# The pool layer of a two-layer decoder trunk: opening by quarters, output weights in other units of memory, and another place for the shared expert's products

### What does this kernel compute?

```python
for i in range(DEPTH):                       # DEPTH = 2
    mod = (silu(c) @ ada_w[i] + ada_b[i])[:, None, :]
    sh1, sc1, g1, sh2, sc2, g2 = split(mod, 6, axis=-1)
    hm = x * (1.0 + sc1) + sh1
    y = multiscale_pool_mixer(hm, ...) if i % 2 == 0 else dilated_attention_mixer(hm, ...)
    x = layer_norm(ALPHA * x + (1.0 + g1) * y, ln1_g[i], ln1_b[i])
    hf = x * (1.0 + sc2) + sh2
    y = moe_ffn(hf, ...)                     # router, 64 experts, shared expert
    x = layer_norm(ALPHA * x + (1.0 + g2) * y, ln2_g[i], ln2_b[i])

def multiscale_pool_mixer(h, w_in, w_grp, ch_scale, w_out):
    u = h @ w_in                             # 256x1024 by 1024x1024
    z = window means of u (2, 4, 8, 16 tokens) minus u
    y = (z by group @ w_grp) * ch_scale
    return y @ w_out                         # 256x1024 by 1024x1024
```

### What does the change do?

The slices 0 to 3 are replaced by quarters. Each of the four quarters brings 1 MB of scale weights, 1 MB of shift weights and 1 MB of w_in; it covers two of the eight blocks of 128 features. TensorE multiplies the four scale quarters and the first two shift quarters, VectorE the last two shift quarters. x and the constants are loaded ahead of them. w_out goes to units 0 to 3, so that the shared expert's weights and expert 2 no longer wait for it, and experts 0 and 1 do instead. In the first layer the shared expert's products take their places from the second layer: half of tile 0's first product ahead of tile 1's transposes, the rest around the router. The transposes of tile 0 move between the halves of the output product, and the modulation slices 9 to 11 are taken at other points.

```diff
-ON_PE = (0, 1, 2, 3, 10, 11, 12, 13, 14, 15)
+ON_PE = (10, 11, 12, 13, 14, 15)
+QUARTERS = 4
+QCOL = D // QUARTERS
...
-        ada_place = [0, 2, 4, 6, "S", 0, 2, 4, 6, "S", "X", "S", 0, 2, 4, 6] + ["S"] * 8
+        ada_place = [None] * 4 + ["S", 4, 6, 8, 10, "S", "X", "S", 0, 2, 4, 6] + ["S"] * 8
...
+        def quarter_w(i, q):
+
+            return units((0, 1, 4, 5)[q] + 2 * i, 1).rearrange("p (k n) -> p k n", k=KD)
+
+        def quarter_sums(i, q):
+
+            return acc[:, i, q % 2 * QCOL:(q % 2 + 1) * QCOL]
+
+        w_in = units(8, 4).rearrange("p (k n) -> p k n", k=KD)
+        w_out = units(0, 4).rearrange("p (k n) -> p k n", k=KD)
...
-            load_ada(0)
             sp.dma_start(x[:, :, :], a["x"][0].rearrange("(t p) d -> p t d", p=P)).then_inc(x_in, 16)
             sp.dma_start(cst[:, :], a["consts"]).then_inc(const_in, 16)
-            load_ada(1)
-            sp.dma_start(units(8, 2), a["pool_w_in"][0]).then_inc(win_in[0], 16)
-            load_ada(2)
-            load_ada(3)
-            sp.dma_start(units(10, 2), a["pool_w_in"][1]).then_inc(win_in[1], 16)
+            for q in range(QUARTERS):
+                rows = slice(q % 2 * UNIT, (q % 2 + 1) * UNIT)
+                for i, kind in enumerate((SC1, SH1)):
+                    sp.dma_start(quarter_w(i, q), a["ada_w"][0, SOURCE[kind], q // 2][:, rows].rearrange("p (k n) -> p k n", k=KD)).then_inc(quarter_in[i][q], 16)
+                sp.dma_start(units(8 + q, 1), a["pool_w_in"][q // 2][:, rows]).then_inc(win_in[q], 16)
             sp.dma_start(bands[:, :, :, :], a["bands"].rearrange("p (t g n) -> p t g n", t=TT, g=4)).then_inc(wgrp_in, 16)
             sp.dma_start(w_grp[:, :, :, :], a["pool_w_grp"].rearrange("p (g a f) -> p g a f", g=4, a=2)).then_inc(wgrp_in, 16)
             load_ada(4)
-            sp.wait_ge(ada_mm, 1)
+            sp.wait_ge(scale_mm, 4)
             load_ada(5)
-            sp.wait_ge(ada_mm, 2)
+            sp.wait_ge(shift_acc, 2)
             load_ada(6)
-            sp.wait_ge(first_u, 1)
-            sp.dma_start(units(8, 2), a["pool_w_out"][0]).then_inc(wout_in[0], 16)
-            sp.wait_ge(ada_mm, 3)
+            for i in range(2):
+                sp.dma_start(units(2 * i, 2), a["pool_w_out"][i]).then_inc(wout_in[i], 16)
+            sp.wait_ge(u_mm, 4)
             load_ada(7)
-            sp.wait_ge(u_mm, 4)
-            sp.dma_start(units(10, 2), a["pool_w_out"][1]).then_inc(wout_in[1], 16)
-            sp.wait_ge(ada_mm, 4)
             load_ada(8)
             sp.wait_ge(ada_acc, 1)
             load_ada(9)
-            sp.wait_ge(y1_mm, KD // 2)
-            load_ada(10)
 
             def shared(L):
 
@@ -532,14 +539,17 @@
                 def load_dn(e, s):
                     sp.dma_start(dn_w(s), dn_all[:, e]).then_inc(lo.dn_in[s], 16)
 
-                for e in range(3):
-                    if L == 0:
-                        sp.wait_ge(ada_acc, (3, 4, 5)[e])
-                        if e == 2:
-                            sp.wait_ge(ada_acc, 6)
-                            load_ada(11)
-                            sp.wait_ge(y_ready, 2 * TT)
-                            shared(0)
+                if L == 0:
+                    sp.wait_ge(ada_acc, 5)
+                    shared(0)
+                    sp.wait_ge(y1_mm, KD // 2)
+                    load_ada(10)
+                    load_gu(2, 2)
+                    load_dn(2, 2)
+                    sp.wait_ge(ada_acc, 6)
+                    load_ada(11)
+                    sp.wait_ge(y_ready, 2 * TT)
+                for e in range(3 if L else 2):
...
-            ada_copy(0)
-            ada_copy(1)
-            for half in range(2):
-                act.wait_ge(sum_read, 2 * half + 2)
-                modulated(0, 0, half, 4)
-                if half == 0:
-                    ada_copy(2)
-                    ada_copy(3)
+            for q in range(QUARTERS):
+                act.wait_ge(scale_mm, q + 1)
+                if q >= 2:
+                    act.wait_ge(sum_mm, q - 1)
+                copy(quarter_sums(0, q), PS[:, 6, 0:QCOL]).then_inc(quarter_copied, 1)
+                if q < 2:
+                    act.wait_ge(shift_mm, q + 1)
+                    copy(quarter_sums(1, q), PS[:, 6, QCOL:2 * QCOL]).then_inc(quarter_copied, 1)
+                act.wait_ge(sum_read, q + 1)
+                act.wait_ge(hT_mm, q + 1)
+                for k in (2 * q, 2 * q + 1):
+                    last = nc.scalar.activation(hT[:, k, 0:P], PS[:, 0, k % 2 * P:(k % 2 + 1) * P], ACT.Identity,
+                                                bias=shiftc[:, 0, k:k + 1], scale=scale[:, 0, k:k + 1])
+                last.then_inc((hq_act, hT_act)[q % 2], 1)
...
-            for half in range(2):
-                for n in (2 * half, 2 * half + 1):
-                    ada_final(n)
-                dve.wait_ge(sum_read, 2 * half + 2)
-                modulated(0, 1, half, 4)
-            gemv(4)
-            gemv(5)
-            gemv(6)
+            for q in range(QUARTERS):
+                if q >= 2:
+                    dve.wait_ge(quarter_in[1][q], 16)
+                    dve.wait_ge(sum_mm, q - 1)
+                    for k in range(KD):
+                        w = quarter_w(1, q)[:, k, :]
+                        if k == 0:
+                            last = V.tensor_scalar(quarter_sums(1, q), w, csil[:, 0:1], None, ALU.mult)
+                        else:
+                            last = V.scalar_tensor_tensor(quarter_sums(1, q), w, csil[:, k:k + 1], quarter_sums(1, q), ALU.mult, ALU.add)
+                        if k == KD - 1:
+                            last.then_inc(shift_acc, 1)
+                        else:
+                            step(last)
+                            step.settle()
+                ks = slice(2 * q, 2 * q + 2)
+                dve.wait_ge(sum_mm, q + 1)
+                step(V.scalar_tensor_tensor(scale[:, 0, ks], PS[:, 7, 0:2], 1.0, cols[:, COL_BIAS + 2 * q:COL_BIAS + 2 * q + 2], ALU.add, ALU.add))
+                step.settle()
+                V.tensor_tensor(shiftc[:, 0, ks], PS[:, 7, 2:4], cols[:, COL_BIAS + KD + 2 * q:COL_BIAS + KD + 2 * q + 2], ALU.add).then_inc(sum_read, 1)
+                dve.wait_ge(sum_read, q + 1)
+                dve.wait_ge(hT_mm, q + 1)
+                for k in (2 * q, 2 * q + 1):
+                    last = V.tensor_scalar(hT[:, k, P:2 * P], PS[:, 1, k % 2 * P:(k % 2 + 1) * P], scale[:, 0, k:k + 1], shiftc[:, 0, k:k + 1],
+                                           ALU.mult, ALU.add)
+                last.then_inc((hq_dve, hT_dve)[q % 2], 1)
+            for n in (4, 5, 6):
+                gemv(n)
             ada_final(4)
+            ada_final(5)
             gemv(7)
             gemv(8)
-            ada_final(5)
-            gemv(9)
...
                     deviation(n, 0)
                     ada_final(6)
                     ada_final(7)
+                    gemv(9)
                     residual(n, 1, 0)
...
-                if L == 0:
-                    ada_final(10)
-                    ada_final(11)
...
+            def transpose_quarter(q):
+
+                for t in range(TT):
+                    for k in (2 * q, 2 * q + 1):
+                        last = nc.tensor.transpose(PS[:, t, k % 2 * P:(k % 2 + 1) * P], x[:, t, k::KD], ident)
+                last.then_inc(hT_mm, 1)
+
+            def quarter_ada(i, q):
+
+                pe.wait_ge(quarter_in[i][q], 16)
+                if q or i:
+                    pe.wait_ge(quarter_copied, 2 * q + i if q < 2 else q + 2)
+                for k in range(KD):
+                    cg = 32 * (k % 4)
+                    last = mm(PS[cg:cg + 32, 6, i * QCOL:(i + 1) * QCOL], crep[:, k, :], quarter_w(i, q)[:, k, :],
+                              start=k < 4, stop=k >= 4, tile_position=(0, cg))
+                last.then_inc((scale_mm, shift_mm)[i], 1)
+
+            def quarter_sum(q):
+
+                pe.wait_ge(quarter_copied, 2 * q + 2 if q < 2 else q + 3)
+                if q >= 2:
+                    pe.wait_ge(shift_acc, q - 1)
+                if q:
+                    pe.wait_ge(sum_read, q)
+                for i in range(2):
+                    one = cst[:, C_SEL:C_SEL + 1] if i == 0 or q < 2 else cst[:, C_ONE:C_ONE + 1]
+                    for k in range(2):
+                        last = mm(PS[:, 7, 2 * i + k:2 * i + k + 1], quarter_sums(i, q)[:, k * P:(k + 1) * P], one, start=True, stop=True)
+                last.then_inc(sum_mm, 1)
+
+            pe.wait_ge(const_in, 16)
+            pe.wait_ge(x_in, 16)
+            transpose_quarter(0)
             pe.wait_ge(ident_ready, 2)
-            pe.wait_ge(x_in, 16)
-            for t in range(TT):
-                transpose_h(0, t)
-            ada_sum(0)
-            ada(1)
-            ada_sum(1)
-
-            def pool_u(half, t, part):
-
-                for k in range(4 * part, 4 * part + 4):
```

(184 more changed lines are left out.)

5 lines of the change are left out of this document (removed).

### What did one profiled run look like?

The page is one execution under the profiler, slowest core; times in us unless marked ns, Lnnn a source line. Parts: engine busy times, 40 slices in busy tenths (PEclk is TensorE's granted clock), DMA queues, the critical chain, the costliest instruction groups (busy, mean ns, idle before and its releaser), DMA issues.

```text
span 1487.0 us, 18232 instructions
## 1 busy us (share of the span) xinstructions
PE 1426.8 (96%) x6970; PEld 780.9 (53%) x6970; DVE 599.2 (40%) x1145; ACT 407.6 (27%) x636; POOL 57.7 (4%) x44
## 2 busy tenths in 40 slices
PE   6999999999999999989999999799999999999994
PEld 3554444444444444468888887454444444444442
DVE  0575122222222222378878678542222222222225
ACT  1223121212121212254555445421111111212122
POOL 0001300000000000030000000002000000000001
PEclk9999999999999999989999999799999999999998
DMA  9995899999999999967446450659999999999990
GB/s 391 425 426 214 334 412 428 425 428 426 426 425 426 426 426 427 424 255 312 147 192 260 186 207 28 259 207 413 423 429 424 429 424 428 425 427 426 427 398 29
DMA packets 50507, 522.09 MB, mean 351 GB/s; under 512 B 5632, under 2 KB 5888, under 8 KB 8224
## 3 DMA queue, kind: packets, MB, share of 16 engines
q1 hardware_dynamic: 48512, 514.61, 83.2%
q0 software_dynamic: 1952, 6.88, 1.2%
HBM read 520.42 MB, written 1.05 MB: 351 GB/s over the span
## 4 chain that ended last, share of the span: by engine, by line
PE 91%; DVE 4%; DMA 2%; ACT 1%; issue 1%; SPq 0%; DVEq 0%; ACTq 0%
PE psum L1562 30%; PE psum L1587 15%; PE psum L1514 9%; PE psum L1523 9%; PE psum L1636 6%; PE psum L1637 3%; PE psum L1639 3%; PE psum L1382 2%; PE psum L1454 2%; PE psum L1427 2%; PE psum L1640 1%; PE psum L1706 1%; PE psum L1574 1%; DMA weights<-in_ada_w 1%; PE psum L1683 1%; PE psum L1479 1%
## 5 line engine op out<-in xcount | busy, mean ns | idle before, releaser
L1562 PE MATMUL psum<-weights,slots_of_tokens 128*64 128x512 f32 x2048 | 450.4, 592 | 0.0
L1562 PEld LDWEIGHTS psum<-weights,slots_of_tokens 128*64 128x64 f32 x2048 | 146.9, 137 | 292.7 <-issue 292.7
L1587 PE MATMUL psum<-weights,hidden_T 128*64 128x512 f32 x1024 | 233.8, 598 | 0.0
L1189 DVE TENSOR_TENSOR hidden<-gate,psum 128x256 f32<-128x256 f32 x64 | 27.0, 422 | 368.3 <-ACT gate L832 368.3
L1203 DVE SCALAR_TENSOR_TENSOR slot_rows<-psum,slot_weight,slot_rows 128x512 fp32r<-128x512 f32 x128 | 96.1, 751 | 193.7 <-ACT slot_rows L840 193.7
L1514 PE MATMUL psum<-slot_matrix,h_parts 128*128 128x512 f32 x576 | 157.3, 399 | 0.0
L1636 PE MATMUL psum<-h_transposed_parts,slice_parts 128*128 128x512 f32 x384 | 139.5, 406 | 6.1 <-DVE h_transposed_parts L1233 5.1
L1523 PE MATMUL psum<-slot_rows,slots_T 128*128 128x512 f32 x528 | 140.4, 408 | 3.7 <-DVE slot_rows L1203 3.7
L1587 PEld LDWEIGHTS psum<-weights,hidden_T 128*64 128x64 f32 x1024 | 67.8, 136 | 132.8 <-issue 132.8
L832 ACT ACTIVATE gate<-psum 128x256 f32<-128x256 f32 x64 | 24.6, 384 | 404.6 <-PE psum L1562 404.6
L1523 PEld LDWEIGHTS psum<-slot_rows,slots_T 128*128 128x128 f32 x528 | 94.6, 189 | 74.7 <-issue 57.3
(11 more groups left out here) (192 smaller groups left out, 1289.7 us busy)
## 6 DMA issues: line engine op xcount, KB each, us to landing
weights<-in_exp_w_gu SPq DMA_DIRECT2D x128, 2048.0 KB, 14.8
weights<-in_exp_w_down SPq DMA_DIRECT2D x128, 1024.0 KB, 14.2
weights<-in_attn_w_in SPq DMA_DIRECT2D x27, 1024.0 KB, 6.9
weights<-in_ada_w SPq DMA_DIRECT2D x12, 2048.0 KB, 19.0
slots_of_tokens<-in_ada_w SPq DMA_DIRECT2D x11, 2048.0 KB, 8.8
slice_raw<-in_attn_w_in SPq DMA_DIRECT2D x9, 1024.0 KB, 5.4
weights<-in_pool_w_in SPq DMA_DIRECT2D x2, 2048.0 KB, 25.6
weights<-in_pool_w_out SPq DMA_DIRECT2D x2, 2048.0 KB, 20.5
```

Source lines behind the costliest of these rows:

```text
L1562: last = mm(PS[j * SLOTS:(j + 1) * SLOTS, BGU, :], XgT[ob][:, k, s0:s0 + SLOTS], gu_w(ws + j)[:, k, :], start=k == 0, stop=k == KD - 1, ti ...
L1587: last = mm(PS[j * SLOTS:(j + 1) * SLOTS, BD + half, :], HT[:, k, j * SLOTS:(j + 1) * SLOTS], dn_w(ws + j)[:, k, half * HALF:(half + 1) * ...
```

### How long did it take before?

| | before |
|---|---|
| time, median of three | 1486.27 us |
| time of the profiled execution | 1489.16 us |
| its span | 1487.0 us |
| TensorE busy | 1426.8 us (96%) |
| VectorE busy | 599.2 us (40%) |
| ScalarE busy | 407.6 us (27%) |
| DMA, mean over the span | 351 GB/s |
| chain that ended last | TensorE 91%, VectorE 4%, DMA 2%, ScalarE 1%, issue 1% |
| loop over the experts of the first layer begins | 149.89 us |

### Did it help?

The edit hardly moved the run time (-0.19%).

The changed kernel takes 1483.21 us (median of 12 runs) beside 1485.74 us for the kernel before (12 runs). The ratio is 0.9981 with a 95% interval of 0.9972 to 0.9990: faster, by 1.5 to 4.2 us and not by the 8.5 us that were forecast.

What follows compares the result with a forecast made beforehand. TensorE was taken to bound the stage ahead of the expert loop. 9 us gained in the opening, minus 1 for waiting, plus 0 to 1 from the shared expert, made about 8.5 us less: 1477.8 us, range 1471.5 to 1484.5.

Steps and rivals of the forecast that it cites:

- opening: From the start to the input product's end: start near 15 us, end near 52 us instead of 61.0, 9 us earlier.
- stays: Output product: its time of 13.73 us per tile was forecast to be unchanged.
- the middle: Output product stage: w_out lands at about 65 us, just when TensorE reaches it, costing 1 us of waiting.
- about as much: Before the expert loop: VectorE's routing chain and the slice-9 product cancel about the 2 to 3 us of returned idle time.
- last stretch: Shared expert, output product to expert loop: 2 to 3 us of idle time return, mostly offset; net gain 0 to 1 us.
- loads of experts 0 and 1: Strongest other side: these 6 MB, held by VectorE's products until 138 us, land near 153 us; time 1490 us.

### Why was the prediction wrong?

The prediction had the direction and the stage right. It forecast 8.5 us less; measured was 2.5 us less (1485.74 to 1483.21), so the size was wrong by more than half.

**Main cause.** The opening's gain was given back in the output product. The forecast held that this product "stays", with 1 us of waiting for w_out. There the changed kernel puts eight transposes of tile 0 between the halves of tile 1's product, and these need tile 0's norm, which stands on VectorE behind the modulation slices 7 and 8. VectorE began slice 7 at 78.77 us instead of 73.43, as it landed: the second half of w_out, 2 MB, now goes ahead of it through DMA engines that are full, and 2 MB are 4.8 to 5.0 us at the measured rate. VectorE reached tile 0's norm 5.0 us earlier than before, but TensorE now wanted it 14.3 us earlier. TensorE then waited 4.13 us, ran the next half of the product 1.70 us longer at a low clock, and had the 1.97 us of transposes inside: 7.8 us lost. With five small loads of GpSimd held back alone (they had gone ahead of slice 7 before the change too), slice 7 started at 73.75 us, the wait went to nothing and the kernel took 1475.00 us, 10.9 us below the kernel before. With seven eighths of VectorE's work on slices 8 and 9 left out the wait went as well, and it took 1476.14 us. That the late landing made the wait is thus shown; that the order of w_out made the late landing rests on the sum of bytes.

**The step that failed** is the middle. The forecast put the middle at 1 us of waiting for w_out; measured were no wait for w_out and 7.85 us lost to VectorE's lateness and the moved transposes. (w_out had landed whole at 73.4 us and not at 65, when 29.7 MB had been moved, 2.2 of them GpSimd's, where the forecast counted 27.) It asked when w_out would land for TensorE, and not when slice 7, behind it in the same queue, would land for VectorE, nor who waits for VectorE. It named VectorE's chain only as something that takes "about as much" as the 2 to 3 us that the last stretch returns, and it saw a hold-up by VectorE's products only as a delay to the loads of experts 0 and 1. Those never held anything: they were issued from 107.8 to 109.1 us and had landed by 134.2 us, not 153, and the chain of waits up to the loop has no load of experts in it.

**It was not the place of the transposes alone.** Put back behind the product, they left the time at 1484.26 us: the product ended 8 us earlier, but tile 1's norm began at 102.14 us instead of 102.49, and two new pauses came with the low clock again (6.70 us for a half product of 3.68).

**Opening: right in kind, too large.** Forecast were an end at 52 us and 9 us gained; measured were 54.96 us and 5.88. Of the 3 us, 2 are its start: 16.99 instead of 15 us. The last of the loads it needs, the first quarter of w_in, landed 11.4 us behind its issue at 3.36 us, at 14.7 us, where the forecast's sum has 12.65 for all of them; the 2 to 3 us taken behind the last landing were 2.3. The chain of waits does not run over that load, though, but from the scale quarter's landing at 9.75 us through 7.1 us of product, copy, product, copy, sums and scaling one after another, which the forecast did not add up. The length from there, 38.0 us (54.96 minus 16.99), was forecast at 37.

**Last stretch: too small.** Forecast was a return of 0 to 1 us net; from the product's end to the loop it took 40.37 instead of 44.20 us, 3.83 less. Of this about 1.1 us are the transposes that had left it. Another 2.5 us are pauses of TensorE that went: 3.03 us before (0.52, 0.62, 0.53, 0.62 and 0.74), 0.53 us after, among them those on the shared expert's weights and hidden rows.

**Sum.** Forecast: 9, minus 1, plus 0 to 1. Measured: 5.9, minus 7.9, plus 3.8, or 1.9 at the start of the loop. Opening and middle together lost 2.0 us, 1.1 of it transposes that only changed place, so the direction came out right by the last stretch, whose size was not foreseen. With the five small loads held back, and so with VectorE no longer behind, the gain was 10.9 us, more than the forecast.

### What carries over to other kernels?

When loads are reordered, compare the landing of each later load before and after, and then who waits for the engine that uses it, even if that engine is busy for only 40% of the span: a slice of VectorE's that landed 5.3 us later went with 4.13 us of waiting and 2.6 us of low clock on TensorE. A product placed between two long ones needs an input that is ready by then in the other engine's fixed order. Moving it back did not help here, neither while VectorE was behind (1484.26 us beside 1483.21) nor once it kept up (1480.44 us beside 1475.00). Small loads that nobody needs yet can be worth holding back while the DMA engines are full: here five of them were worth 8.2 us (1483.21 minus 1475.00).

### What did the runs show that was not expected?

A pause of 4.13 us cost 1.70 us more in the product behind it and about 0.9 us in the transposes, and in the run with the transposes put back two pauses, of 1.79 and 0.80 us, went with a granted clock of 0.62 over 10 us and a half product of 6.70 us instead of 3.68. With these 3.0 us the two pauses of 2.6 us come to over twice their length. The pause of the changed kernel and its clock add up to about 6.8 us (4.13, 1.70 and 0.9). With the five loads held back the stretch from the end of the opening to the loop was 6.97 us shorter, which this nearly accounts for; the medians differ by 8.2 us, and the last 1.2 us have no place in the traces.
